# Attention rounds reordered: scores in pairs, gate pieces as 1, 5 and 2, pooled rows evicted behind the third exponential

### What does this kernel compute?

```python
h = rmsnorm(x, mix_norm[l])
u = h @ w_in[l]                       # pool channels | q | k | v, 512 each
y_pool = pool_mixer(u_pool, pool_w[l], pool_scale[l]) @ w_branch_pool[l]
y_attn = chunk_attention(q, k, v, rel_bias[l]) @ w_branch_attn[l]
gates = jax.nn.sigmoid(h @ w_gate[l] + b_gate[l]).reshape(b, s, N_BRANCHES, d)
merged = gates[:, :, 0] * y_pool + gates[:, :, 1] * y_attn
x = x + merged @ w_out[l]

# chunk_attention: 8 heads of 64, a chunk of 64 queries sees 9 chunks of keys
scores = einsum('bnqhd,bnkhd->bhnqk', qc, kb) * (HEAD_DIM ** -0.5)
scores = where(valid, scores + bias, finfo(float32).min)
p = softmax(scores, axis=-1)
out = einsum('bhnqk,bnkhd->bnqhd', p, vb)
```

### What does the change do?

TensorE issues the scores of the second and third unit of a round in a row, and those of the fourth and fifth; the round's gate pieces come as one, five and two. ScalarE evicts the pooled rows of a round behind its third exponential, where it did so before the first. VectorE adds the biases in the new order of the scores.

```diff
@@ TensorE, attention
                     scores(i + 1)
-                    gates(2)
                     scores(i + 2)
-                    gates(4)
+                    gates(5)
                     values(i)
                     scores(i + 3)
-                    gates(1)
+                    scores(i + 4)
+                    gates(2)
                     values(i + 1)
-                    scores(i + 4)
                     values(i + 2)
                 step(pool)
@@ ScalarE, attention
                 for i in range(0, N_UNITS, 5):
-                    if i:
-                        step(pool)
                     exps(i)
                     if i:
                         inverse(i - 1)
-                    for n in range(1, 5):
-                        exps(i + n)
+                    exps(i + 1)
+                    exps(i + 2)
+                    if i:
+                        step(pool)
+                    exps(i + 3)
+                    exps(i + 4)
                 step(pool)
@@ VectorE, attention
                     if i:
                         zero(i - 1)
+                    zero(i)
                     bias(i + 1)
-                    zero(i)
+                    bias(i + 2)
                     step(pool)
-                    bias(i + 2)
                     if i:
                         divide(m - 1)
                     zero(i + 1)
                     first_gates(m, 0)
+                    zero(i + 2)
                     bias(i + 3)
-                    zero(i + 2)
+                    bias(i + 4)
                     step(pool)
                     first_gates(m, 1)
-                    bias(i + 4)
                     zero(i + 3)
                     step(pool)
```

### What did one profiled run look like?

One profiled execution on the slowest core, in us unless ns is written; L12 is line 12 of the kernel. 1 busy time (PEld: TensorE's weight loads), 2 busy tenths in 40 slices (PEclk: granted clock), 3 DMA queues, 4 the chain that ended last, 5 costly groups with the idle time before them and its releaser, 6 DMA issues.

```text
span 1508.3 us, 20127 instructions; the slowest of 8 cores (1504.4 to 1508.3 us)
## 1 busy us (share of the span) xinstructions
PE 1477.1 (98%) x7574; PEld 669.1 (44%) x7574; DVE 550.4 (36%) x880; ACT 461.3 (31%) x696; POOL 99.6 (7%) x157
## 2 busy tenths in 40 slices
PE   5999999999999999999999999999999999999997
PEld 2444444444444444444444444444444444444445
DVE  2323325112536565222335322224626556122124
ACT  3313112211357635123122311112358534111112
POOL 0000000001000004000000000000000004000000
PEclk9999999999999999999999999999999999999999
DMA  9853345998640443633353983344430642442323
GB/s 196 190 102 60 58 86 97 191 176 146 106 85 2 75 94 93 111 76 67 58 129 72 188 221 58 56 77 83 83 63 2 105 91 47 95 80 47 61 52 112
DMA packets 32478, 142.85 MB, mean 95 GB/s; under 512 B 2816, under 2 KB 5248, under 8 KB 21888
## 3 DMA queue, kind: packets, MB, share of 16 engines
q0 software_dynamic: 18000, 115.09, 43.4%
q1 hardware_dynamic: 14384, 26.48, 5.5%
HBM read 248.25 MB, written 8.39 MB: 170 GB/s over the span
## 4 chain that ended last, share of the span: by engine, by line
PE 93%; DMA 3%; DVE 2%; ACT 1%; issue 1%; POOL 0%; DVEq 0%; SPq 0%; ACTq 0%; POOLq 0%
PE ps L585 44%; PE ps L601 22%; PE ps L515 10%; PE ps L703 7%; PE ps L766 4%; PE ps L749 3%; DMA xs<-xT 2%; PE ps L725 2%; DMA ring<-wst 1%; PE ps L519 1%; DVE hs L1159 1%; PE ps L648 1%; PE ps L664 0%; PE ps L789 0%; DVE xs L1426 0%
## 5 line engine op out<-in xcount | busy, mean ns | idle before, releaser
L585 PE MATMUL ps<-hs,ring 128*128 128x512 bf16 x3168 | 689.3, 380 | 4.5 <-DMA ring<-wst 4.1
L585 PEld LDWEIGHTS ps<-hs,ring 128*128 128x128 bf16 x3168 | 309.9, 98 | 381.4 <-issue 10.4
L601 PE MATMUL ps<-areg,ring 128*128 128x512 bf16 x1518 | 331.9, 380 | 0.0
L1225 DVE TENSOR_TENSOR areg<-ftmp,ps 128x512 bf16<-128x512 f32 x198 | 135.6, 687 | 520.6 <-PE ps L585 487.9
L953 ACT ACTIVATE ftmp<-ps 128x512 f32<-128x512 f32 x198 | 118.2, 597 | 505.2 <-PE ps L585 505.1
L601 PEld LDWEIGHTS ps<-areg,ring 128*128 128x128 bf16 x1518 | 148.9, 98 | 179.1 <-issue 1.9
L457 POOL DMA_DIRECT2D ring<-wst x123 | 65.0, 529 | 1310.0 <-PE ps L585 616.3
L895 ACT ACTIVATE sqt<-xs 128x512 bf16<-128x512 f32 x105 | 65.2, 629 | 277.6 <-DVE xs L1239 233.7
L515 PE MATMUL ps<-areg,ring 128*128 128x512 bf16 (+1 forms) x544 | 117.0, 367 | 0.0
L1239 DVE SCALAR_TENSOR_TENSOR xs<-ps,xs 128x512 f32<-128x512 f32 x69 | 47.6, 690 | 155.7 <-PE ps L601 155.7
L703 PE MATMUL ps<-hs,ring 128*128 128x512 bf16 x384 | 83.9, 379 | 0.0
(11 more groups left out here) (91 smaller groups left out, 733.4 us busy)
## 6 DMA issues: line engine op xcount, KB each, us to landing
ring<-wst POOLq DMA_DIRECT2D x81, 1024.0 KB, 9.8
ring<-wst POOLq DMA_DIRECT2D x40, 704.0 KB, 6.7
xs<-xT SPq DMA_DIRECT2D x3, 2048.0 KB, 24.1
outT<-xs SPq DMA_DIRECT2D x12, 512.0 KB, 22.6
areg<-xT SPq DMA_DIRECT2D x3, 1536.0 KB, 9.0
xs<-xT SPq DMA_DIRECT2D x8, 512.0 KB, 13.4
outT<-xs SPq DMA_DIRECT2D x8, 256.0 KB, 2.6
ring<-wst POOLq DMA_DIRECT2D x2, 512.0 KB, 8.9
```

The costliest lines, as they stand in the source:

```text
L585: ins = t.matmul(bank_ap(b), ring[:, k % RING_SLOTS, base + kc * 128:base + (kc + 1) * 128], hs[:, kc, cols], start=(kc == 0), stop=(kc == 7))
L601: ins = t.matmul(bank_ap(b), ring[:, sl, j * 128:(j + 1) * 128], a_ap(j, s), start=(j == 0), stop=(j == NJ - 1))
L1225: e.tensor_tensor(out=a_ap(j, s), in0=ftmp[:, TMP.of("silu", p, j, s), :], in1=bank_ap(BANK.of("up", p, j, s)), op=ALU.mult).then_inc(s_dv ...
```

### How long did it take before?

| | |
|---|---|
| time, median of three runs | 1511.98 us |
| profiled execution: time | 1509.86 us |
| profiled execution: span of the slowest core | 1508.3 us |
| TensorE matmul busy | 1477.1 us, 98% |
| VectorE busy | 550.4 us, 36% |
| ScalarE busy | 461.3 us, 31% |
| scores matmuls (line 725), share of the chain that ended last | 2% |
| values matmuls (line 749) | 3% |
| gate matmuls in attention (line 766) | 4% |

### What was expected?

TensorE was taken to bound the kernel in the attention stages; 27 us from fourteen longer rounds plus about 0.5 us per first round gave 1512 + 28 = 1540 us. Predicted 1539 us, range 1526 to 1548.

### Faster or slower?

New time over old: 1.0166, so slower.

| | before | after |
|---|---|---|
| time, median | 1511.97 us | 1537.69 us |
| ratio after to before, 95% interval | | 1.0166 (1.0151 to 1.018) |
| profiled execution: time | 1509.86 us | 1536.73 us |
| profiled execution: span of the slowest core | 1508.3 us | 1535.2 us |
| TensorE matmul busy | 1477.1 us, 98% | 1463.7 us, 95% |

The kernel became 25.7 us slower by these medians. One of the five executions before and two of the five after ran in a slower state, over 10% longer; without them the medians are 1511.96 and 1536.83 us, 24.9 apart, and the ratio leaves them out too. In the profiled executions the two attention stages are 12.08 and 13.75 us longer, 25.8 together, of 26.9 us by which the span grew, so nearly everything lies in the stages that the change touches. No engine's busy time grew by more than 0.7 us; TensorE waits.

A forecast was written before the change was run, and what follows sets the result against it.

The forecast's parts named there:

- 0.4 us per round for two pairs of scores: Attention rounds on TensorE: a lone scores block wastes about 0.2 us in shape switches; two pairs save 0.4 us per round.
- the 6.7 of the forecast: Both attention stages: the saving from fewer shape switches, 6.7 us over sixteen rounds.
- The outcome that was named as the strongest other one: Attention rounds: eviction comes before the fifth gate piece needs the bank, only the switches' saving left, about 1506 us; no chance given.
- 10.3 us: Length of a new attention round, from 8.36 us before, 1.95 longer.
- 6.15 us after the first scores: Pooled product's PSUM bank in a round: free at about 6.15 us, wanted by TensorE at about 3.8.
- the terms given for it: ScalarE in a round: values end about 2.15 us after first scores, inverse 1.24, two exponentials 2.04, eviction 0.68.
- The rest of the round: TensorE after the bank wait: 4.80 us, less one gate piece and one switch pair, 4.15.
- fourteen rounds of 1.95 us more: Seven rounds of each attention stage have a pooled product: 14 x 1.95 = 27 us added.
- 0.5 for the first round of each stage: First rounds lose about 0.5 us each, as the third scores wait for the first exponential uncovered.

### Why was the prediction right?

**The direction and its cause.** The main cause is the late eviction of the pooled rows. ScalarE evicts them only behind the inverse and three exponentials; the second gate product of a round needs the same PSUM bank, and TensorE, which takes its matmuls in program order, stands in front of it 14 times for 1.8 to 2.1 us, 25.8 us in all. With this eviction alone put back in front of the first exponential the kernel took 1506.3 us against 1510.6 before; with it alone moved in the old kernel, 1549.1 us. The forecast of 1539 us named this wait; measured were 1537.7. That the idle time equals the slowdown is chance: by the ratios, 1.0166 with the late eviction and 0.9966 with the early one, the late eviction costs 30 us in the new order (fourteen rounds of 10.00 in place of 7.95 us are 28.7 of them), and the rest of the change gives back 5.

**The switches.** The forecast gave 0.4 us per round for two pairs of scores that need no change of operand shape between them (64*128 for scores, 128*64 for gates and values). With the eviction back in front a round is 7.95 us against 8.36, 0.41 less: right, though for sixteen rounds this is 6.4 to 6.6 us and not the 6.7 of the forecast. Five separate scores blocks a round become three, two fewer, so a block that stands alone between other matmuls costs about 0.2 us. The Trainium skill, TensorEngine Tiling (Array Packing), Key Properties, says that a change of tiling mode drains the TensorE; by that page a lone scores block pays for two such drains. The traces fit this, with about 0.2 us for a lone block; that a drain takes this time no run here shows. The outcome that was named as the strongest other one, 1506 us if the eviction came in time, is what the kernel with the early eviction took.

**The size of a round.** Forecast were 10.3 us, measured 10.00. The bank was to be free 6.15 us after the first scores (the terms given for it make 6.11), and TensorE went on after 5.87 (467.50 - 461.63). Most of these 0.28 us lies in the two exponentials ahead of the eviction: 2.04 us were read from a pair of rows of the kernel before, and 1.81 were measured from the start of the first to the start of the eviction (466.67 - 464.86). There are two reasons. The next activation starts 0.10 us before the recorded end of the one ahead (466.67 against 465.76 + 1.01 = 466.77), so the sum of durations is too long by that. And the pair read from the kernel before held a wait: its second exponential began at 469.56 us (468.55 + 2.04, less 1.03 for one), 0.09 us after VectorE had finished its bias (468.77 + 0.70 = 469.47). So that pair had the pitch of VectorE and not that of ScalarE. VectorE's row of the kernel before, and the two biases in the kernel after:

```profile
468.77 0.70 DVE L1353 TENSOR_TENSOR ps<-ps,biasT 128x512 f32<-128x512 f32 x1 [0.43 <-PE ps L725]
```

```profile
463.98 1.26 DVE L1354 TENSOR_TENSOR ps<-ps,biasT 128x512 f32<-128x512 f32 x2
```

In the new order the second bias is done at 465.24, 0.52 us before its exponential starts at 465.76. The rest of the round, forecast at 4.15 us, took 4.13.

**The whole sum.** The forecast was 28 us: fourteen rounds of 1.95 us more, and 0.5 for the first round of each stage. On the profiled core twelve full rounds of 1.64 us more are 19.7 us, and the last round of each stage is 1.43 longer, 2.9 together. The third scores of each stage's first round wait for the first exponential with nothing to cover it: the first rounds grew by 0.62 and 0.64 us, 1.3 together. In one round of each stage the wait for the bank is 2.06 in place of 1.80 us, which adds 0.5. In one of these two, in stage B, the clock fell after the wait, which the forecast did not have: this round is 11.84 us (1187.37 - 1175.53), 1.6 more than the other, 10.25 (501.89 - 491.64). Together 26.0 us, and the stages grew by 25.8. So the forecast put its rounds 0.3 us too long, 4 us over fourteen, and left out a clock loss and two longer waits, 2 us. These errors have opposite signs; that the total came closer than the rounds is luck in part.

### What carries over to other kernels?

When products that two engines evict share a ring of PSUM banks, the place of an eviction in its engine's program is a deadline for whoever takes the bank next: write down when the bank is wanted and how much work stands ahead of the eviction, and put it in front where it costs nobody anything, as here (7.95 us a round against 10.00). Look at each part of a bundled change by itself: here a part worth 0.41 us a round was hidden by another that cost 2.05 (10.00 - 7.95). And when a duration is taken from a row with a count of two, look at whether the second had to wait, because the pitch may be another engine's. When a row names an engine for a wait, look in the program at whether the instruction waits for it at all: here an exponential was named where, by the program, the instruction waits for a division that ended at nearly the same time.

### What did the runs show of the hardware?

TensorE's clock fell inside a stage that keeps it busy most of the time. In the kernel before with the late eviction alone, TensorE stood still for 2.10 us in each round of 10.65 us. Its granted clock was 0.86 over one round and 1.00 over the next, with the same matmuls; in the slow part they took twice their time, which is the lower level, 1.2 in place of 2.4 GHz. In the changed kernel, with waits of 1.80 us in rounds of 10.00, it fell once in the two stages on the profiled core, after a wait of 2.06 us; TensorE's timeline and the window there:

```profile
1181.65 1.05 PE L766 MATMUL ps<-hs,ring 128*64 128x512 bf16 x8 [2.06 <-ACT areg L1084]
1182.51 0.82 PE L749 MATMUL ps<-Pt,Vt 128*64 128x512 bf16 x4
1183.26 1.04 PE L725 MATMUL ps<-areg,Kt 64*128 64x256 bf16 x8
1184.23 1.92 PE L766 MATMUL ps<-hs,ring 128*64 128x512 bf16 x8
1185.93 1.18 PE L749 MATMUL ps<-ftmp,Vt 128*64 128x512 bf16 x12
```

```profile
1181.00:1190.00 9.00, 8.05 (x70) 3.88 (x73) 2.99 (x9) 3.96 (x5) 0.00 (x0) 0.81 0.01 2
```

The eight gate matmuls at 1184.23 take 1.70 us to the next row, at 1185.93, where the eight at 469.46 in the round shown above take 0.88 (470.34 - 469.46). Each fall cost about 1.6 us here (12.23 against 10.65 us a round, and 11.84 against 10.25). What makes one wait of 2.1 us lower the clock and the next one not was not tried. In the profiled execution with the early eviction, where a steady round has no wait at all, TensorE's mean clock on the eight cores is 0.997 or 0.998; with the late eviction alone it is 0.993 to 0.996.
